# Two pairs of split buffers exchanged for four raw buffers in a two-layer decoder trunk

**Profile.** One profiled execution on the slowest core, in us unless ns is written; L12 is line 12 of the kernel. 1 busy time (PEld: TensorE's weight loads), 2 busy tenths in 40 slices (PEclk: granted clock), 3 DMA queues, 4 the chain that ended last, 5 costly groups with the idle time before them and its releaser, 6 DMA issues.

```text
span 788.8 us, 9188 instructions; the slowest of 8 cores (784.4 to 788.8 us)
## 1 busy us (share of the span) xinstructions
PE 770.9 (98%) x3520; PEld 568.3 (72%) x3520; DVE 537.3 (68%) x608; ACT 419.4 (53%) x529; POOL 50.8 (6%) x52
## 2 busy tenths in 40 slices
PE   8999999999999999999999989999999999999987
PEld 7888888888888888888876556675556755547774
DVE  4565454553544636446667698898898989988877
ACT  5441231322322223225565688787787778767875
POOL 2400000000000000003250110000100000000000
PEclk9999999999999999999999999999999999999998
DMA  8993222223323233231457599999999999999995
GB/s 252 343 332 123 103 97 95 87 100 107 105 83 101 86 107 107 81 107 54 151 198 227 165 333 340 327 336 324 338 333 328 342 316 345 322 344 323 336 337 161
DMA packets 48193, 171.47 MB, mean 217 GB/s; under 512 B 5759, under 2 KB 6098, under 8 KB 48148
## 3 DMA queue, kind: packets, MB, share of 16 engines
q1 hardware_dynamic: 47860, 170.57, 64.7%
q10 hardware_dynamic: 288, 0.30, 0.3%
HBM read 170.59 MB, written 0.26 MB: 217 GB/s over the span
## 4 chain that ended last, share of the span: by engine, by line
PE 77%; DVE 10%; DMA 8%; ACT 2%; issue 1%; POOL 0%; ACTq 0%; DVEq 0%; POOLq 0%
PE ps L532 15%; PE ps L531 15%; PE ps L530 15%; PE ps L537 10%; PE ps L538 10%; PE ps L539 10%; DMA raw<-stream 7%; DVE wlo L1262 3%; DVE split_more L1262 2%; PE ps L525 1%; DMA x<-x_in 1%; DVE gx L1270 1%; ACT gx L983 1%; DVE x L1335 1%; PE ps L554 1%
## 5 line engine op out<-in xcount | busy, mean ns | idle before, releaser
L928 ACT ACTIVATE whi<-raw 128x1024 fp32r<-128x1024 f32 x173 | 179.3, 1055 | 246.8 <-PE ps L532 226.2
L1262 DVE TENSOR_TENSOR wlo<-raw,whi 128x1024 fp32r<-128x1024 f32 x173 | 210.7, 1239 | 19.5 <-ACT whi L928 19.4
L530 PE MATMUL ps<-gx,whi 128*128 128x512 f32 x348 | 135.9, 391 | 0.0
L532 PE MATMUL ps<-gx,wlo 128*128 128x512 f32 x348 | 135.4, 389 | 0.0
L531 PE MATMUL ps<-gx,whi 128*128 128x512 f32 x348 | 135.4, 389 | 0.0
L1262 DVE TENSOR_TENSOR split_more<-raw,split_more 128x1024 fp32r<-128x1024 f32 x64 | 76.2, 1216 | 0.3 <-ACT split_more L928 0.2
L531 PEld LDWEIGHTS ps<-gx,whi 128*128 128x128 f32 x348 | 65.3, 188 | 13.8 <-issue 0.2
L530 PEld LDWEIGHTS ps<-gx,whi 128*128 128x128 f32 x348 | 65.3, 188 | 13.8 <-issue 0.2
L532 PEld LDWEIGHTS ps<-gx,wlo 128*128 128x128 f32 x348 | 65.3, 188 | 13.5
L928 ACT ACTIVATE split_more<-raw 128x1024 fp32r<-128x1024 f32 x64 | 66.1, 1052 | 5.8 <-PE ps L539 3.1
L530 PE MATMUL ps<-h,whi 128*128 128x512 f32 x176 | 68.5, 389 | 0.0
(11 more groups left out here) (220 smaller groups left out, 1240.3 us busy)
## 6 DMA issues: line engine op xcount, KB each, us to landing
raw<-stream SPq DMA_DIRECT2D x241, 512.0 KB, 14.1
raw_more<-stream SPq DMA_DIRECT2D x78, 512.0 KB, 18.1
x<-x_in SPq DMA_DIRECT2D x3, 512.0 KB, 12.3
raw<-stream SPq DMA_DIRECT2D x2, 256.0 KB, 5.7
x<-x_in ACTq DMA_DIRECT2D x1, 256.0 KB, 7.0
x<-x_in SPq DMA_DIRECT2D x1, 256.0 KB, 8.1
pool_w<-w_pool SPq DMA_DIRECT2D x1, 256.0 KB
out<-x_tok SPq DMA_DIRECT2D x2, 128.0 KB, 2.3
```

The costliest lines, as they stand in the source:

```text
L530: pe.matmul(dst, hi, moving_hi, start=begin, stop=False)
L532: return pe.matmul(dst, lo, moving_hi, start=False, stop=end)
L928: act.activation(split_unit(u)[0], raw_unit(u), ACT.Copy).then_inc(hi_done, 1)
L1262: dve.tensor_tensor(lo, raw_unit(u), hi, ALU.subtract).then_inc(lo_done, 1)
```

**Old kernel.**

| what | value |
|---|---|
| time, median of 3 runs | 794.77 us (792.85 to 816.47) |
| the profiled execution's own time | 790.63 us |
| its span, slowest core (1) | 788.8 us |
| spans of the 8 cores | 784.4 to 788.8 us |
| TensorE busy | 770.9 us (98%) |
| VectorE busy | 537.3 us (68%) |
| ScalarE busy | 419.4 us (53%) |
| hi of a unit on ScalarE, mean | 1055 ns |
| lo of a unit on VectorE, mean | 1239 ns |
| HBM read | 170.59 MB |
| loads into `raw` and `raw_more`, median from issue to landing | 14.1 and 18.1 us |

**Task.**

```python
def swiglu(h, w_gate, w_up, w_down):
    return (jax.nn.silu(h @ w_gate) * (h @ w_up)) @ w_down
...
    for l in range(DEPTH):
        x = x + 0.5 * swiglu(rms_norm(x, ffn1_norm[l]), ffn1_w_gate[l], ffn1_w_up[l], ffn1_w_down[l])
        h = rms_norm(x, mix_norm[l])
        ...
        if l % 2 == 0:
            ...
            x = x + even_mixer(h, ...)
        else:
            x = x + odd_mixer(h, odd_w_in[i], conv_w[i], odd_w_out[i])
        x = x + 0.5 * swiglu(rms_norm(x, ffn2_norm[l]), ffn2_w_gate[l], ffn2_w_up[l], ffn2_w_down[l])
```

**Patch.** Three constants change. `EXTRA` counts the raw slots in the reused memory, 10 before and 14 after; `MORE_SPLIT` the pairs there, 3 before and 1 after. Four raw units take the room of two pairs (16 KB of each partition). A slot of the new kind is first filled once the queries and keys are transposed (`qT_ps`), and both stand at the head of the ring of slots. The slots over `x` become four, all waiting for the last head's weighted values (`o_ps`).

```diff
 RAW = 20
 GX_SLOTS = 8
-X_SLOTS = 2
-EXTRA = GX_SLOTS + X_SLOTS
+X_SLOTS = 4
+QK_SLOTS = 2
+EXTRA = GX_SLOTS + X_SLOTS + QK_SLOTS
 SPLIT = 4
-MORE_SPLIT = 3
+MORE_SPLIT = 1
...
     oldest = [u % RAW for u in sorted(range(FIRST_EXTRA, FIRST_EXTRA + RAW), key=lambda u: u + 3 * (u - RAW in WHOLE))]
-    ring = []
+    ring = [RAW + GX_SLOTS + X_SLOTS + i for i in range(QK_SLOTS)]
     for i in range(GX_SLOTS // 2):
         ring += [RAW + 2 * i, RAW + 2 * i + 1, oldest[i]]
     ring += oldest[GX_SLOTS // 2:BEFORE_X] + [RAW + GX_SLOTS + i for i in range(X_SLOTS)] + oldest[BEFORE_X:]
...
                 elif RAW <= raw_slot[u] < RAW + GX_SLOTS:
                     sp.wait_ge(w_used, U_V + (raw_slot[u] - RAW) // 2 + 1)
-                elif raw_slot[u] == RAW + GX_SLOTS:
+                elif RAW + GX_SLOTS <= raw_slot[u] < RAW + GX_SLOTS + X_SLOTS:
                     sp.wait_ge(o_ps, HEADS)
+                elif raw_slot[u] >= RAW + GX_SLOTS + X_SLOTS:
+                    sp.wait_ge(qT_ps, 1)
                 sp.dma_start(raw_unit(u), stream[u]).then_inc(raw_in[raw_slot[u]], 16)
```

**Effect.** New time over old: 1.0111, so slower.

The changed kernel takes 804.0 us (median of 4 runs, 803.33 to 804.63), the kernel before 795.06 us (4 runs): a ratio of 1.0111, with a 95% interval of 1.0097 to 1.0125. It is 1.1% slower, 8.9 us by the medians, where 3.2 us less was forecast.

The account below looks back on a forecast made before the run. The prediction took the weight stream, 1.58 us a unit, to bound the kernel. Two units earlier give -3.2 us, two other slots 0 to 0.7, turn costs mostly covered: about -3.2, so 791.6 us, range 787 to 798.

Parts of the forecast that it names:

- Two more units in before 449 us: Weight stream before the queue fills for good: the two slots over queries and keys load two more units in idle time.
- The delay of the pair at the head of the ring: Issue queue: the pair that left at 407.1 us waits for the transposes, some 5 us longer; later releases stay.
- 3.2 us off, nearly all of it reaching the end: End of the kernel: two units loaded earlier, 2 x 1.58 us, bring the end forward by 3.2 us.
- Two pairs fewer cost something at each turn, mostly covered by the stream being the slower side: Turns between layers: split-ahead shrinks from seven units to five; an unsized cost, mostly hidden behind the slower stream.
- The way to slower: Five turns each lose 2.5 us of VectorE time and the end becomes compute-bound: +12.4 - 3.2, 804 us; chance 0.03.

**Why the prediction was wrong.**

The main cause of the slowdown is the two pairs of split buffers, not the four raw buffers: with the pairs cut to five and the raw buffers as before the kernel took 804.8 us, the same as with the whole change (804.0), against 795.1 before. With six pairs it took 795.5 us.

- **Two more units in before 449 us: right.** From 410 to 430 us the cores moved 286 GB/s for 235, 1.0 MB, which is two units. The delay of the pair at the head of the ring was 2.2 us, not 5.
- **3.2 us off, nearly all of it reaching the end: wrong.** The stream did end earlier: from 770 to 800 us the DMA share (median of the cores) was 0.29 with the whole change and 0.40 in the kernel before with longer leads in its last network, which has the raw slots of before and met the same rate; 0.11 of 30 us is 3.3 us. That this is the forecast 3.2 is partly luck. Beside the run with five pairs and the raw slots of before (0.52, median of four cores) it is 7 us: five pairs alone bring the stream in later (DMA share 0.87 to 0.90 from 450 to 480 us, 0.99 to 1.00 in the kernel before), which was not in the sum. None of it reached the end. With five pairs the time was the same with the new slots (804.0 us) and without (804.8), since the products, not the stream, now ended last: TensorE had 26.4 us of work after 770 us, in place of 12.9.
- **Two pairs fewer cost something at each turn, mostly covered by the stream being the slower side: this is the step that failed.** The stretch from the first turn to the last took 254.4 us for 244.8, and the last network 71.5 for 64.6: 16.4 us together, where I had counted zero. In the stretch of the turns nothing covered it. The DMA share was 1.00 there, but TensorE was busy too, 258.3 of 260 us in the kernel before, on units that had been loaded already; and with the longer leads in its last network alone the stretch took 244.8 us again, though the stream ran at 328 GB/s for 332. The stream was the later side only at the end, where ScalarE waited 8.8 us for it in the kernel before and not at all in the changed one. A cover exists there but is smaller than the loss: longer leads in the last network of the kernel before made that network 5.7 us longer in the trace, part of which may be its slower stream, and the whole 0.07%, within the error. Of the 16.4 us of the two traces 2.7 came back after the last network, and 8.9 are left in the medians (the profiled execution of before lies 4.4 us under its median).
- **The rule behind the failed step** was to compare rates: 1.58 us a unit for the stream, 1.24 for VectorE. Rates say nothing of a turn. In it TensorE lives off the units split already, and VectorE and ScalarE have other work, 5.4 us from a residual sum to the split activations. From 455 to 706 us TensorE waited 1.1 us for split activations with seven pairs, 2.7 with six, 5.0 with five. In the last network the loss has another cause, order: the lead constants were written for seven pairs, and with five they put VectorE's multiply behind two splits that wait for ScalarE, 2.78 us before the first one. Cutting those two constants by two brought 799.3 us, and 4.7 of the 8.9 us back. Cutting the leads in the turns as well brought nothing more (ratio 1.0040 for 1.0044): TensorE's wait for activations fell from 5.0 to 0.6 us and its wait for split units rose from 1.8 to 7.4.
- **The way to slower** that was named, two units' time lost in each of five turns and an end bound by compute, gave 804 us. Its end bound by compute is what happened, and a loss in turns is part of it; that the time agrees is luck. The kernel has four turns, of which three lost 3.0, 1.6 and 1.6 us and the last nothing. The stretches between them lost 3.3 us and the last network 6.9, and the 3.2 us of the stream that were taken off never reached the end.

Why five pairs fall short and six don't, when each unit takes the same work, is argued from the turn's length and was shown only by the two counts. What costs the odd mixer its 2.4 us is open. Six pairs with the slots over queries and keys wasn't tried.

**What to carry to other kernels.**

Size a buffer between two engines by the longest stretch in which its filler is away or held, not by the rates; look at the turns and not at the mean, and expect a threshold, as here between six pairs and five. A share of 1.00 for the transfers doesn't say that they set the pace: look at what the consumer does in the same stretch, and whether anything waits for a transfer. Before memory moves from one stage's buffer to another's, ask which stage would end last afterwards: bringing the stream forward is worth nothing once the products end later. And constants that say how far one in-order engine works ahead belong to the number of buffers: whoever changes one checks the other.

**What was not expected of the hardware.**

- The rate of the stream differs between executions: from 480 to 740 us the cores moved 332 to 333 GB/s in the profiled execution of before, which was its quickest, and 328 to 331 GB/s in those of the changed kernel and of four experiments; 1% of 300 us is 3 us, as much as the gain that was forecast. What sets the rate stays open. The Trainium skill ("HBM Reference", Specifications (TRN2)) puts a core's share at about 358 GB/s with both cores of a pair loading; no run here reached that over such a stretch.
- The kernel before, which waits for this stream, spreads over 792.85 to 797.95 us in 24 executions, the changed one, which doesn't, over 803.33 to 804.63 in only 4.
- TensorE's clock on core 1 was granted at a mean of 0.76 from 760 to 780 us in the changed kernel (16.7 us busy in 20) and of 0.85 in the one before (16.3 us busy), a mix of the levels of 1.2 and 2.4 GHz. From 701 to 771 us four cores of the changed kernel had 0.95 and four 1.00, and the last network took 70.1 to 71.5 us on the first and 69.2 to 70.3 on the others; with the shorter leads in the last network all eight had 1.00. What parts the two kinds of core stays open.
